# An mLSTM head's group-norm statistics, taken two steps earlier and ahead of the preceding head's shift

**Trace summary.** One profiled execution on the slowest core, in us unless ns is written; L12 is line 12 of the kernel. 1 busy time (PEld: TensorE's weight loads), 2 busy tenths in 40 slices (PEclk: granted clock), 3 DMA queues, 4 the chain that ended last, 5 costly groups with the idle time before them and its releaser, 6 DMA issues.

```text
span 3630.4 us, 53595 instructions
## 1 busy us (share of the span) xinstructions
PE 3536.7 (97%) x20848; PEld 3020.8 (83%) x20848; DVE 2510.6 (69%) x3198; ACT 1803.4 (50%) x2527; POOL 284.8 (8%) x317
## 2 busy tenths in 40 slices
PE   9999899999999999999999999999999999999999
PEld 7777788887678888899977798899999977789988
DVE  4455666666854667788667577876878676578885
ACT  3335344436533444655555456555655554546554
POOL 0001000000200000100000220000000000310000
PEclk9999999999999999999999999999999999999999
DMA  4001256422015563677621015776777421017774
GB/s 186 36 29 42 95 161 188 142 99 94 24 35 174 174 173 124 170 207 220 169 94 50 12 53 164 209 217 183 186 213 205 134 107 50 1 65 211 207 200 132
DMA packets 70668, 475.18 MB, mean 131 GB/s; under 512 B 7952, under 2 KB 8336, under 8 KB 17552
## 3 DMA queue, kind: packets, MB, share of 16 engines
q1 hardware_dynamic: 46224, 303.97, 23.0%
q0 software_dynamic: 24192, 167.78, 21.2%
HBM read 404.62 MB, written 2.10 MB: 112 GB/s over the span
## 4 chain that ended last, share of the span: by engine, by line
PE 73%; DVE 17%; ACT 6%; DMA 2%; issue 2%; DVEq 0%; POOL 0%; ACTq 0%; SPq 0%; POOLq 0%
PE ps L670 71%; DVE split L2535 7%; DVE arena L2535 4%; ACT arena L1482 3%; PE ps L679 2%; DVE arena L2539 2%; ACT split L1482 2%; DVE X L2539 2%; DMA ring<-in_wts 2%; DVE arena L3628 1%; ACT L1482 1%; DVE ring L2535 0%; DVE arena L2531 0%; DVEq L2527 0%; DVE small L2551 0%
## 5 line engine op out<-in xcount | busy, mean ns | idle before, releaser
L670 PE MATMUL ps<-split 128*128 128x512 f32 (+1 forms) x16236 | 2947.9, 341 | 43.0 <-DVE split L2535 14.7
L670 PEld LDWEIGHTS ps<-split 128*128 128x128 f32 x16236 | 2498.6, 190 | 411.8 <-issue 59.6
L2535 DVE TENSOR_TENSOR split<-ring,split 128x1024 fp32r<-128x1024 f32 x674 | 822.9, 1221 | 415.9 <-ACT split L1482 366.2
L1482 ACT ACTIVATE split<-ring 128x1024 fp32r<-128x1024 f32 x674 | 709.7, 1053 | 706.3 <-PE ps L670 645.4
L1482 ACT ACTIVATE arena<-ps 128x512 f32<-128x512 f32 (+5 forms) x672 | 347.4, 517 | 377.2 <-PE ps L670 258.1
L670 PE MATMUL ps<-arena 128*128 128x128 f32 (+9 forms) x3344 | 485.1, 297 | 23.2 <-DVE arena L2535 9.4
L670 PEld LDWEIGHTS ps<-arena 128*128 128x128 f32 (+2 forms) x3344 | 393.9, 190 | 98.3 <-issue 66.1
L1482 ACT ACTIVATE split<-arena 128x1024 fp32r<-128x1024 f32 (+2 forms) x242 | 251.8, 1040 | 218.8 <-PE ps L670 130.2
L2535 DVE TENSOR_TENSOR split<-arena,split 128x1024 fp32r<-128x1024 f32 (+2 forms) x242 | 290.1, 1199 | 79.1 <-ACT split L1482 59.5
L2535 DVE TENSOR_TENSOR arena<-arena 128x512 f32<-128x512 f32 (+8 forms) x306 | 216.5, 708 | 32.4 <-ACT arena L1482 14.9
L2535 DVE TENSOR_TENSOR arena<-arena,ps 128x512 f32<-128x512 f32 x264 | 181.5, 687 | 60.2 <-PE ps L670 29.3
(11 more groups left out here) (114 smaller groups left out, 1206.1 us busy)
## 6 DMA issues: line engine op xcount, KB each, us to landing
ring<-in_wts SPq DMA_DIRECT2D x260, 1024.0 KB, 5.5
arena<-in_wts POOLq DMA_DIRECT2D x80, 1024.0 KB, 8.4
ring<-ring POOLq DMA_DIRECT2D x28, 1024.0 KB, 9.6
ring<-arena POOLq DMA_DIRECT2D x24, 1024.0 KB, 7.9
ring<-in_wts SPq DMA_DIRECT2D x41, 512.0 KB, 3.5
ring<-in_wts POOLq DMA_DIRECT2D x14, 1024.0 KB, 7.9
arena<-arena POOLq DMA_DIRECT2D x6, 1024.0 KB, 10.0
arena<-in_wts POOLq DMA_DIRECT2D x8, 512.0 KB, 4.6
```

The lines of the kernel that those rows point to most:

```text
L670: return e.matmul(out, l, r, start=start, stop=stop, skip_group_check=True)
L1482: o.sig(a.activation(out, i, f, **kw), sig)
L2535: o.sig(v.tensor_tensor(out, a, b, op), sig)
```

**Old kernel.**

| | before |
|---|---|
| time, median of 3 runs | 3633.99 us (3633.64 to 3635.41) |
| the profiled execution: its time, its span | 3632.21 us, 3630.4 us |
| TensorE busy, of the span | 3536.7 us, 97% |
| VectorE busy | 2510.6 us, 69% |
| ScalarE busy | 1803.4 us, 50% |
| the stretch 342 to 383 us (mLSTM): TensorE busy in 352-361, in 372-383 | 7.69 of 9.00 us, 7.68 of 11.00 us |
| granted TensorE clock in that stretch, as a share of full speed | 1.00 |

**Reference program.**

```python
def _mlstm(q, k, v, o, ig, fg, conv_w, norm_g):
    ...
        num = e_inter[..., None] * jnp.einsum('bhld,bhvd->bhlv', qc, C) + jnp.einsum('bhls,bhsv->bhlv', S, vc)
        den = e_inter * jnp.einsum('bhld,bhd->bhl', qc, n) + S.sum(-1)
        hc = num / jnp.maximum(jnp.abs(den), jnp.exp(-m_t))[..., None]
    ...
    mu = hs.mean(-1, keepdims=True)
    var = jnp.square(hs - mu).mean(-1, keepdims=True)
    hn = ((hs - mu) * lax.rsqrt(var + LN_EPS)).reshape(B, T, A_W) * norm_g
    return (hn * jax.nn.sigmoid(o.astype(jnp.float32))).astype(dt)
```

**Modification.** The statistics of a head join `over` in one stage, which moves from 5 to 4; `moments` as a stage of its own (6) goes. The shift moves from stage 8 to stage 9, so that of head h comes at step 4h + 12, and the statistics of head h + 1 at step 4h + 11. No instruction is added or taken away on any engine, and only VectorE's order changes.

```diff
             stt(y, x, -1.0, x, ALU.mult, ALU.max)
             tt(y, y, cols[:, 1, 0:4, h], ALU.max)
             stt(y, y, 1e-5, y, ALU.mult, ALU.mult)
-
-        def moments(t):
-            h = t // 4
-            if t % 4 < 3:
-                return
             for c in range(4 * h, 4 * h + 4):
                 bns(E.BST[:, c, :], E.QK[:, h, (c - 4 * h) * 128:(c - 4 * h + 1) * 128])
                 bna(E.BAG[:, c, :], E.BST[:, c, :])
...
-        mix = mlstm_rounds(None, weigh, None, None, None, over, moments, None, shift, None, gated, *[None] * 3, back)
+        mix = mlstm_rounds(None, weigh, None, None, over, None, None, None, None, shift, gated, None, None, None, back)
```

**After the run.** The edit hardly moved the run time (+0.18%).

| | before | after |
|---|---|---|
| time, median of 21 runs each (those of before include the 3 above) | 3638.0 us (3629.73 to 3642.72) | 3644.08 us (3638.78 to 3650.16) |
| ratio | | 1.0018 (95% interval 1.0012 to 1.0024) |
| span of the profiled execution | 3630.4 us | 3637.0 us |
| TensorE / VectorE / ScalarE busy | 3536.7 / 2510.6 / 1803.4 us | 3538.9 / 2513.2 / 1804.0 us |
| the mLSTM stretch (see below) | 57.71 us | 66.27 us |

A forecast was written before the change was run, and what follows sets the result against it. TensorE bounds the whole span, but a VectorE-ScalarE loop bounds the mLSTM stretch. Delays of 6 + 0.8 + 1.9 - 0.5 = 8.2 us, less half to one, were put as +7 us: 3641 us, range 3636.5 to 3644.5.

The forecast's parts named there:

- A longer loop closes: mLSTM stretch: shift waits for next head's statistics, they for ScalarE's copy, and that copy of head h+2 for head h's normalization.
- The sum: Delays of the mLSTM normalizations: 6 + 0.8 + 1.9 - 0.5 = 8.2 us at the last head; +7 us overall.
- 6 us late at head 0: Head 0's normalization, at 354.06 before, comes about 360, after head 1's copy and 3 us of statistics, weights, split and add.
- half to one microsecond taken up by TensorE: End of the mLSTM stretch: TensorE's tile ahead of the last transposes absorbs half a microsecond to one of the delay.
- Nothing after that has slack: Behind the last transposes of the mLSTM, the remaining delay is passed on in full; forecast +7 us.
- The rival, the copies early enough for the statistics to fit into VectorE's waits: mLSTM: statistics fit VectorE's waits, last two loops lose 3.4 us, time ends near 3630 us; no chance of its own given.
- that middle gap: Second of three gaps between starts of the heads' normalizations in the mLSTM: estimated 10.0 us, before 8.1.
- the first three: Among the sum's terms: head 0's normalization 6 us late, then gaps of 11.2 us (before 10.4) and 10.0 (before 8.1).
- the delay at the last head: The last head's normalization in the mLSTM starts 8.2 us late, before TensorE takes up any of it.
- TensorE's values did start late: Head 2's values on TensorE, starting at 357.15 before after 0.58 us of waiting, start near 360.5; weights some 3 us later.

**Where the prediction was right, and where it failed.**

**Main cause.** The shift of a head, a 0.17 us instruction that ScalarE's normalization waits for, was moved behind the next head's statistics on VectorE. In VectorE's order it then also stands behind weights, a weight split and a residual add. Head 0's shift, whose inverse root was ready at 349.5 us, came at 359.07 (before, at 353.05, in a trace in which the mLSTM starts 1.0 us later), and ScalarE stood idle for 6.24 us ahead of the first normalization and for 4.22, 4.67 and 3.62 us ahead of the others. With the shift put back ahead of the statistics, and the statistics left early, the mLSTM stretch (first exponential to the first layer-norm statistics behind it) fell from 66.27 us to 59.21 (57.71 before the change), and the kernel's ratio from 1.0018 to 1.0002 (0.9992 to 1.0011); a second profile of it had 62.19 us, with TensorE's granted clock at 0.50 and 0.56 over two batches of values that ScalarE waited for, which by an estimate from the same batches at full clock makes 3.8 of its 4.5 us over before. With the shift alone one stage later, and the statistics left where they were, the stretch was 61.02 us: some 3.3 us come from the split and the residual add ahead of the shift, and the rest only when it also stands behind the statistics. With VectorE's order kept as changed, but ScalarE not waiting for the shift (its group norm left out), the stretch was 57.73 us. Taking that one wait away takes the loss out of the stretch; in the whole time it isn't shown, as the interval of that run's ratio, 1.0006 (0.9998 to 1.0015), is too wide.

**"A longer loop closes."** Right. The prediction said that the next head's statistics need ScalarE's copy of that head, which ScalarE has behind an earlier head's normalization. In the trace after, ScalarE's exponentials and its copy of head 2 (364.74) stand behind the normalization of head 0 (359.27); VectorE waited for the copy until 366.10, and the next shift came behind that. Before, the loop ran from the normalization through copy, gate and statistics back to it. For head 3 the first profile has the second half of the copy end a wait of 0.60 us for TensorE's values; in a second profile of the same kernel it came straight behind ScalarE's own work, as predicted.

**The sum.** It said 6 us late at head 0, then gaps of 11.2, 10.0 and 7.6 us between the starts of the normalizations, 8.2 us late at the last head, and half to one microsecond taken up by TensorE ahead of the last transposes. Measured in the stretch: 6.2 us late; gaps of 11.46, 10.47 and 7.54; 9.1 at the last head; 8.56 at the end of the stretch, so 0.5 taken up (ScalarE's wait for the last transposes fell from 2.88 to 2.36 us). In the second profile the middle gap was 9.95, and the end 8.02 late. The only term off by more than 0.3 us is that middle gap, where TensorE's low clock added 0.5; but the first three were all put too low, together by 0.9 us in the first profile.

**"Nothing after that has slack."** Right: the next 1039.0 us took 1038.5.

**The rival, the copies early enough for the statistics to fit into VectorE's waits (3630 us).** It didn't happen: VectorE waited 0.89 and 1.57 us for the copies of heads 2 and 3. The statistics did leave the wait between gate and shift, but in the last loop the gap fell only from 8.07 to 7.54 us, since a split and a second residual add came to stand ahead of the shift.

**What failed.** The step is the last one, from the sum to the forecast. The terms made 8.2 us less half to one, which is 7.2 to 7.7 us; it was put down as 7 us, 0.19%. The largest chance, 0.53, then went to a change within 0.2%, and 0.44 to slower by more. But 0.2% of 3633.99 us is 7.3 us, inside 7.2 to 7.7; only the rounding put the sum below it, and no term of the sum spoke for the time staying as it was. What the runs showed is a slowdown: the ratio is 1.0018, and its interval, 1.0012 to 1.0024, lies wholly above 1. In the stretch 8.56 and 8.02 us were lost in two profiles, 0.24% and 0.22% of the time; the term that was too small is the delay at the last head, 8.2 us, which measured 9.1 and 8.5. The predicted ratio, 3641 to 3633.99, was 1.0019; that it came so close to 1.0018 is partly luck, as the stretch lost 1.0 to 1.6 us more than the 7 us forecast. The time, 3644.08 us, is at the top of the range given, 3636.5 to 3644.5, because the kernel before had a median of 3638.0 us in 21 runs and not the 3633.99 of the first three.

**What was argued beside it.** TensorE's values did start late, as the prediction had it (3 us of waiting in place of 0.58). That isn't what most of the time was lost to: with the shift put back ahead of the statistics TensorE still waited 2.98 us for the values of head 2, and 7.1 of the 8.6 us were gone; and with ScalarE not waiting for the shift the stretch was as long as before, with waits of 3.25 and 2.11 us for the values of heads 2 and 3. A small cost of the late values at full clock isn't ruled out.

**What to carry to other kernels.**

When an instruction moves in an in-order program, look at what it now stands behind, and not only at what it leaves: here 2.35 us of statistics left one wait, and with the weights, the split and the residual add behind them pushed a 0.17 us instruction back by 7 us, and the work of the engine that waited for it by 6. Work that is needed late can be taken early only if it waits for nothing that is itself behind the result that it delays; a copy on the other engine closed that loop. And where single runs scatter by more than the effect, measure a stretch of the trace between two fixed instructions, and profile it more than once: it repeated to 0.5 us in the changed kernel, but to 3 us where the clock fell ahead of what was waited for.

**What the runs showed of the hardware.**

TensorE's granted clock fell from 1.00 to 0.50 of full speed (2.4 to 1.2 GHz) behind some waits of this stretch and not behind others, and not in every execution of one kernel. The table has the waits ahead of the values, the granted clock (mean of a window at their start) and what the matmuls then took:

| kernel, profile | head 2: wait, clock, 24 matmuls | head 3: wait, clock, 20 matmuls |
|---|---|---|
| changed, first | 2.97 us, 0.53, 5.19 us | 2.85 us, 0.50, 4.64 us |
| changed, second | 2.97 us, 1.00, 3.85 us | 3.33 us, 0.58, 4.12 us |
| statistics early, shift kept, first | 2.98 us, 0.50, 4.95 us | 2.41 us, 1.00, 2.47 us |
| statistics early, shift kept, second | 2.97 us, 0.50, 6.39 us | 2.38 us, 0.56, 4.11 us |
| changed, no wait for the shift | 3.25 us, 1.00, 3.55 us | 2.11 us, 1.00, 2.47 us |

The length of the wait alone doesn't tell: the clock was low behind one of 2.38 us and full behind one of 3.25. In the changed kernel the low clock cost the stretch half a microsecond, since ScalarE waited for the shift anyway; with the statistics early and the shift kept it cost, by an estimate from the same matmuls at full clock, 1.4 us in one profile and 3.8 in the other. The Trainium skill, "TensorE: Matmul & The Clock Gate", section "What's actually happening", gives these two levels and says, of the matmuls at the start of a kernel, that the number of slow ones varies from run to run. The profiles show such a variation in the middle of a kernel: 0.53 and 1.00 behind the same wait of 2.97 us in two runs of the changed one.
